# Weights of the third and fourth expert issued only when the last rows of the router are stored

### Which function is being tuned?

```python
h = h + hybrid_mixer(h, mem, ...)
xf = rmsnorm(h, g_ffn)                       # 1024 x 1024
# top-1 of 8 groups, then top-2 of its 8 experts, for every token
expert_ids, weights = route(xf)
for each block of tokens of one expert e:    # 64 experts
    yb = (silu(xb @ w1[e]) * (xb @ w3[e])) @ w2[e]
h = h + weighted sum of the two expert rows of each token
out = rmsnorm(h, g_final)
```

### Which lines change?

On SyncE's instruction stream, the waits for the stores of the last `h` and `xf` rows and for the last transposed `xf` tile, which stood between the first half of expert 3's up weights and its down weights, now stand ahead of the up and down weights of expert 2 and the first half of expert 3's. The number, size and order of the transfers is the same.

```diff
             sp.wait_ge(dve_filled, out_job(NT - 1, 1) + 1)
+
+            for s in range(2):
+                sp.wait_ge(h_stored[s], 16 * (NT // 2))
+                sp.wait_ge(xf_stored[s], 16 * (NT // 2))
+            sp.wait_ge(act_filled, jobs_end(act_jobs, "xfT"))
             up, down = expert(bass.ds(2, 1))
             expert_up(up, 2)
             expert_down(down, 2)
             up, down = expert(bass.ds(3, 1))
             expert_up(up, 3, halves=(0,))
-
-            for s in range(2):
-                sp.wait_ge(h_stored[s], 16 * (NT // 2))
-                sp.wait_ge(xf_stored[s], 16 * (NT // 2))
-            sp.wait_ge(act_filled, jobs_end(act_jobs, "xfT"))
             expert_down(down, 3)
             sp.wait_ge(rows_picked, 1)
             expert_up(up, 3, halves=(1,))
```

### What did one profiled run look like?

The page is one execution under the profiler, slowest core; times in us unless marked ns, Lnnn a source line. Parts: engine busy times, 40 slices in busy tenths (PEclk is TensorE's granted clock), DMA queues, the critical chain, the costliest instruction groups (busy, mean ns, idle before and its releaser), DMA issues.

```text
span 2087.3 us, 38809 instructions
## 1 busy us (share of the span) xinstructions
PE 1720.7 (82%) x13684; PEld 928.6 (44%) x13685; DVE 559.9 (27%) x1273; ACT 402.1 (19%) x914; POOL 402.0 (19%) x506
## 2 busy tenths in 40 slices
PE   7999999999999999999576767775777777767564
PEld 4576556644444444455343434443434444434332
DVE  5619223541122322356610111110101111111105
ACT  4011313411211111111111211121211221111113
POOL 1961001172151241001110111110111111101003
PEclk9999999999999999999698989898878989979877
DMA  6320411001110110472699999999999999999996
GB/s 203 151 60 9 151 41 46 21 21 41 50 41 31 61 31 30 162 293 95 275 374 416 412 409 409 406 403 416 412 405 418 405 376 416 409 408 413 420 398 256
DMA packets 96099, 511.10 MB, mean 245 GB/s; under 512 B 30304, under 2 KB 48736, under 8 KB 70944
## 3 DMA queue, kind: packets, MB, share of 16 engines
q1 hardware_dynamic: 79744, 461.37, 55.8%
q0 software_dynamic: 8864, 27.02, 3.5%
q10 hardware_dynamic: 7440, 22.04, 2.7%
HBM read 479.97 MB, written 34.35 MB: 246 GB/s over the span
## 4 chain that ended last, share of the span: by engine, by line
PE 54%; DMA 36%; issue 4%; DVE 4%; POOL 1%; POOLq 1%; ACT 0%; ACTq 0%; SPq 0%; DVEq 0%
DMA gain_b<-xf_rows,gather_idx 18%; DMA tokens<-expert_token_table 16%; PE act_bank L1078 14%; PE act_bank L848 13%; PE dve_bank L1078 6%; PE dve_bank L1144 5%; PE act_bank L1243 5%; PE dve_bank L855 3%; PE act_bank L1255 2%; PE dve_bank L848 1%; DMA unit<-in_w_in 1%; DVE unit L1580 1%; PE act_bank L855 1%; PE dve_bank L1255 1%; PE dve_bank L1061 1%
## 5 line engine op out<-in xcount | busy, mean ns | idle before, releaser
L855 PE MATMUL dve_bank<-ident,gain_b 32*128 32x32 f32 x808 | 75.9, 238 | 225.3 <-DMA gain_b<-xf_rows,gather_idx 213.4
L1243 PE MATMUL act_bank<-unit,gain_a 128*32 128x256 f32 x3200 | 195.0, 398 | 26.8 <-issue 26.2
L2062 DVE TENSOR_TENSOR gain_a<-gain_a,act_bank 128x128 f32<-128x128 f32 x100 | 28.7, 287 | 695.9 <-ACT gain_a L1491 681.4
L1255 PE MATMUL act_bank<-unit,gain_a 128*32 128x256 f32 x2368 | 182.9, 461 | 14.2 <-DVE gain_a L2064 11.6
L855 PEld LDWEIGHTS dve_bank<-ident,gain_b 32*128 32x128 f32 x808 | 66.6, 156 | 270.3 <-issue 270.3
L1491 ACT ACTIVATE gain_a<-act_bank 128x128 f32<-128x128 f32 x101 | 28.0, 278 | 819.9 <-PE act_bank L1243 804.3
L1078 PE MATMUL act_bank<-norm_store,unit 128*128 128x512 f32 x384 | 168.7, 592 | 0.0
L797 POOL COPY gather_idx<-tokens 32x1 int32 x100 | 17.7, 177 | 753.8 <-DMA gain_b<-xf_rows,gather_idx 508.0
L1243 PEld LDWEIGHTS act_bank<-unit,gain_a 128*32 128x32 f32 x3200 | 106.1, 116 | 119.5 <-issue 62.2
L1078 PE MATMUL act_bank<-unit,unit 128*128 128x512 f32 x288 | 127.5, 592 | 0.0
L802 POOL DMA_INDIRECT gain_b<-xf_rows,gather_idx x101 | 94.0, 931 | 125.3 <-PE dve_bank L855 107.5
(11 more groups left out here) (315 smaller groups left out, 2050.6 us busy)
## 6 DMA issues: line engine op xcount, KB each, us to landing
unit<-in_w SPq DMA_DIRECT2D x112, 2048.0 KB
norm_store<-in_w SPq DMA_DIRECT2D x32, 2048.0 KB
mid_store<-in_w SPq DMA_DIRECT2D x32, 2048.0 KB
rows_store<-in_w SPq DMA_DIRECT2D x16, 2048.0 KB
unit_results<-side ACTq DMA_DIRECT2D x100, 128.0 KB, 6.2
unit<-in_w_gate SPq DMA_DIRECT2D x12, 1024.0 KB, 5.1
unit<-in_w_in SPq DMA_DIRECT2D x4, 2048.0 KB, 8.3
unit_results<-unit POOLq DMA_DIRECT2D x4, 2048.0 KB, 13.4
```

The source lines that it names most:

```text
L855: ins = nc.tensor.transpose(bank[:, n * rows:(n + 1) * rows], block_, ident[0:rows, 0:rows])
L1243: ins = nc.tensor.matmul(act_bank[0][h * CAP:(h + 1) * CAP, 0:2 * FQ].rearrange("t (w n) -> t w n", w=2), xT[:, k], w13[s][:, :, k, h * FQ ...
L1255: ins = nc.tensor.matmul(y_bank[s][z * CAP:(z + 1) * CAP, 0:DQ], hidT[:, j], w2s[s][:, j, z * DQ:(z + 1) * DQ], start=j == 0, stop=j == QU ...
L2062: v.tensor_tensor(hid, silu_g, act_bank[0][:, FQ:2 * FQ], ALU.mult).then_inc(per_slot["hid_ready"][s], 1)
```

### How fast was the old version?

| what | before |
|---|---|
| median of 3 runs | 2086.33 us (2085.6 to 2088.24) |
| the profiled execution, its span | 2089.14 us, 2087.3 us |
| PE, DVE, ACT busy over the span | 82%, 27%, 19% |
| bytes moved by DMA over the span | 511.10 MB, mean 245 GB/s |
| SyncE's wait for the last `xf` store (line 595) | 21.8 us |
| median time of the four `xf` stores between 960 and 1200 us, issue to landing | 7.1 us |
| DMA share of engines, 40 slices of 52 us, slices 25 to 39 | 9 in every slice |

### What was expected?

The prediction took the stream of about 400 MB of weights to bound the kernel: 18.7 us of new idle time, less about 3 and less 10, leaves 5.7 us more, so 2092 us, range 2087 to 2097.5 us.

### Did it help?

Run time stayed within half a per cent, up by 0.17%.

| | before | after |
|---|---|---|
| median | 2086.7 us (2084.98 to 2089.42, 11 runs) | 2090.93 us (2087.93 to 2093.18, 11 runs) |
| ratio | | 1.0017, 95% interval 1.0010 to 1.0025, so 2.1 to 5.2 us slower |
| profiled execution, its span | 2089.14 us, 2087.3 us | 2088.97 us, 2087.3 us |
| last projection matmul ends | 1005.07 us | 1002.74 us |
| first weight of expert 2 issued | 1005.10 us | 1017.68 us |

The two profiled executions have the same span although the medians differ, and the table says why: in the second the mixer happened to end 2.3 us earlier, in code that the change does not touch. So the two traces are compared from the end of the last projection matmul on. From there the kernel before needs 2087.3 - 1005.07 = 1082.2 us and the changed one 2087.3 - 1002.74 = 1084.6 us, 2.4 us more, within the 2.1 to 5.2 us of the ratio.

The account below looks back on a forecast made before the run.

Parts of the forecast that it names:

- The transfers set the pace behind the mixer: From 1050 to 1950 us DMA share is 1.00 at 407 to 417 GB/s, TensorE busy under three quarters of that time.
- The stream starts 18.7 us later: At the seam, weights wait for the last xf store, landing at 1023 to 1024.5 us: 18.7 us of new idle time.
- The last stores move meanwhile, 3 us: During the new wait, the last two row stores and token tables move anyway, taking about 3 us off the idle time.
- The old pause gives back 10 us: The stream's gap at about 1042 to 1048.5 us, with partly filled slices nearby, vanishes and returns about 10 us.
- The earlier gather of the first tokens brings nothing at the end: First gather starts about 5 us before 1029.73 us, but its successors run beside weights; no gain expected at the end.
- The way to the other side: Rival: units start 6 us sooner, refills run without small gaps, delay wholly repaid, 2085 us; no chance of its own given.
- The delay of the stream passes to the end unchanged: After the seam the weight stream has no slack, so the end moves by the remaining 5.7 us.

### Why was the prediction right, and its cost 2 us too large?

The main cause: the stream of weights, which sets the end, starts 14.9 us later after the mixer and gets most of that back, but not all. In the traces the first weight of the third expert is issued 0.03 us after the last projection matmul before the change and 14.9 us after it with the change; 120 us after that matmul the changed kernel is 1.60 MB behind, 3.9 us at 411 GB/s, and the time measured is 1.0017 times that of before, 2.1 to 5.2 us more. The prediction said 2092 us, a cost of 5.7 us, which is above that interval; 2090.93 us was measured, so the time came out closer than the cost.

- **The transfers set the pace behind the mixer: right.** With the weights held another 13 us, until the last rows were picked, the kernel took 2103.11 us, 12.2 us more than the changed one, although the first gather of tokens shrank to 2.9 us. With the weights as in the changed kernel and the first gather 8.1 us later, it took 2091.38 us, 0.4 us more. Delay of the stream is paid; delay of the units behind a full queue is hardly paid, between nothing and about 3 us of 8.1.
- **The stream starts 18.7 us later: the mechanism right, the size wrong, and this is the term that was most off.** I let the last row store take 5 to 7 us with no weights beside it and land 18 to 19.4 us after the last projection. It took 2.6 us, and the weights were issued at 14.9 us. I had a median of 7.1 us of four stores, but the trace has a landing for only two of them, 2.6 us for one that ran without weights and 11.5 us for the one beside them, and 7.1 us is the middle between the two. Over all stores of that line with a landing, the trace of the kernel before has a median of 2.6 us.
- **The last stores move meanwhile, 3 us: right.** Two rows are 1.05 MB, 2.6 us at 411 GB/s.
- **The old pause gives back 10 us: right in kind, about 8.4 us in size.** In the kernel before the transfers stand still from about 1042 to 1048 us, until the first slot is refilled. The 8.4 us are what is left over, 14.9 less 2.6 less 3.9, and were not measured by themselves; in the trace of before the slices from 1007.5 to 1051 us add up to 9.0 us less than a steady 411 GB/s, of which 7.9 are at that pause. That the pause was a price in the kernel before was shown by making it longer: with the first gather held until the fourth expert's weights had landed, the first refill came 9.6 us later and that kernel was 9.4 us slower (6.3 to 12.7). That the change ended it because the queue is full, and not because units start earlier, is shown by the changed kernel with its first gather 8.1 us later: the stream still flowed at 410 to 453 GB/s when the first refill was issued. So the predicted sum was 18.7 - 3 - 10 = 5.7 us, and by the traces it is 14.9 - 2.6 - 8.4 = 3.9 us.
- **The earlier gather of the first tokens brings nothing at the end: right, as far as the runs can tell.** Counted from the last projection it came 7.6 us earlier, not 5, and took 8.35 us where it had taken 8.14, with weights beside it in both. With that gather put 8.1 us back the changed kernel took 0.4 us more, so what it brings lies between nothing and about 3 us. The way to the other side, in which earlier units pay the delay back wholly and the time is 2085 us, did not come: the changed kernel was 2.1 to 5.2 us slower.
- **The delay of the stream passes to the end unchanged: right for the larger part.** It is not a rigid shift. In bytes the changed kernel was 3.9 us behind at 120 us after the last projection and 1.1 us at 900 us, and its profiled execution ended 2.4 us later; with the weights held 13 us more these were 15.9, 12.4 and 13.0 us. Whether some of the lag is made up on the way, or the one trace of before drifted, no run here shows. Counted from the last projection, the changed kernel's refills ran, from the second one on, between 2.5 us ahead of and 6 us behind those of before, and the last refill was 2.6 us behind. With the weights held 13 us more they ran 11.7 to 18.2 us behind those of before from the eighth refill on, and the last was 14.2 us behind.
- **The chances, and luck.** Slower by over 0.2% had 0.62, within 0.2% had 0.33. The ratio of 1.0017 falls within 0.2%, but its interval has the bound inside. That the forecast lay within 1.1 us of the measured median is in part luck: its start of the stream was 3.8 us too late, and what it took off for the stores and for the pause was about 2 us too much, so the errors partly cancel. With the start of 14.9 us alone put right, the same sum gives 14.9 - 3 - 10 = 1.9 us, 2088 us, further from the measured time than before.

With only the first half of the fourth expert's up weights held back and the third expert's weights issued as before, the time stayed that of before (1.0004, 0.9995 to 1.0013): holding one transfer of 2.1 MB behind 6.3 MB of others costs nothing that the runs can tell, holding all four costs 2.1 to 5.2 us.

### What carries over to other kernels?

Where a stream of transfers sets the end, a wait moved ahead of it costs its length less what flows meanwhile and less the pauses later on that the delayed queue covers, so look for those pauses before pricing the delay. Compare the bytes moved since a common event at the seam: here it gave the cost to about two microseconds from one trace each, when the spans of two executions differ by as much for other reasons. Try several lengths of the stretch: with one that ends before the last pause, or hundreds of microseconds later, the figure was another: for the kernel before with its gather held, 1.0 us behind in a stretch of 45 us, and 9.4 in one of 60. And take the duration of a transfer for a quiet stretch from rows in which it ran alone, not from a median that mixes both.

### What did the runs show of the hardware?

- **A row store beside weights lands late: its packets first wait, and then take turns with larger ones.** Two stores of 0.5 MB on ScalarE's queue took 3.1 and 2.6 us alone, and 11.2 and 11.5 us when 8.4 MB of weights had been issued on SyncE's queue by 1007 us. In the trace of the kernel before, the second one was issued at 1017.25 us, and by 1021 us only 8 packets of its queue had moved beside 112 of the weights' queue. From 1021 to 1025 us 93 packets of its queue with 0.38 MB moved beside 95 of the weights' queue with 1.31 MB. So the packets went about one for one, and the store, whose packets are some 4 KB against up to 16 KB, got 22% of the bytes. The Trainium skill ("DMA: Bandwidth & Descriptors", Queues, rings and completion order) says that each DMA engine takes turns between the queues that have work, packet by packet. From 1021 us on the trace agrees with that rule, 93 packets beside 95. Why hardly any packet of the store moved in the 3.75 us before, no run here shows.
- **A transfer can be called landed well after the flow has stopped.** With only the first half of the fourth expert's up weights held, the stream fell to 30 and 5 GB/s between 1024.5 and 1027.5 us, and the store that SyncE waited for landed at 1027.0 us. 30 GB/s is near what one of 16 engines moves of 411 GB/s, so a single late engine would fit; no run here shows which part was late.
- **Alone, half a megabyte is quick.** 2.6 us from issue to landing. The Trainium skill ("DMA: Bandwidth & Descriptors", Anatomy of one DMA) gives 2.0 us plus the bytes at 436 GB/s for transfers issued by GpSimd, an estimate of 3.2 us for this size; the store on ScalarE's queue measured less.
- **A gather of 32 rows took 2.9 us with no weights beside it and 8.35 us with them**, in two kernels that differ only in when the weights are issued.
